# First-stage weights loaded with conversion by GpSimd, and the first block's values behind the second chunk's keys

**Profiler page.** One profiled execution on the slowest core, in us unless ns is written; L12 is line 12 of the kernel. 1 busy time (PEld: TensorE's weight loads), 2 busy tenths in 40 slices (PEclk: granted clock), 3 DMA queues, 4 the chain that ended last, 5 costly groups with the idle time before them and its releaser, 6 DMA issues.

```text
span 1899.1 us, 38612 instructions; the slowest of 8 cores (1885.7 to 1899.1 us)
## 1 busy us (share of the span) xinstructions
PE 1715.6 (90%) x14192; PEld 733.3 (39%) x14192; DVE 556.4 (29%) x832; ACT 1413.6 (74%) x1681; POOL 367.0 (19%) x515
## 2 busy tenths in 40 slices
PE   2799999987999588998999999999989999999997
PEld 1344444432444233433334344333333343334435
DVE  2446666754111011123113031132023131222212
ACT  1356656543333389898999998999999999999991
POOL 0222222322333120012022021121001030212222
PEclk9899999999999779999999999999999999999999
DMA  6773444423444374375477375576426475657694
GB/s 168 212 217 117 163 144 137 138 79 90 152 148 132 93 161 129 111 157 105 118 192 156 102 151 134 154 159 146 120 81 139 118 151 140 137 147 132 160 194 93
DMA packets 273827, 264.89 MB, mean 139 GB/s; under 512 B 102160, under 2 KB 232336, under 8 KB 273520
## 3 DMA queue, kind: packets, MB, share of 16 engines
q1 hardware_dynamic: 166512, 176.38, 32.1%
q0 software_dynamic: 104336, 83.13, 22.3%
q10 hardware_dynamic: 2800, 2.91, 0.6%
HBM read 241.13 MB, written 42.21 MB: 149 GB/s over the span
## 4 chain that ended last, share of the span: by engine, by line
PE 46%; ACT 13%; issue 3%; DMA 1%; DVE 1%; POOL 0%; ACTq 0%; SPq 0%; POOLq 0%; DVEq 0%
PE b_Z L1019 15%; PE b_Z L1062 11%; ACT b_LW L1357 7%; PE b_Z L1093 6%; ACT b_LW L1350 6%; PE b_Z L1053 4%; PE b_Z L1073 4%; PE b_Z L1113 3%; PE b_Z L1104 3%; PE b_Z L1024 1%; DMA b_KT<-kt_d 0%; DMA f_gg<-g_d 0%; DVE b_Oacc L1306 0%; DMA b_V<-v_d 0%; ACT L1352 0%
## 5 line engine op out<-in xcount | busy, mean ns | idle before, releaser
L1350 ACT ACTIVATE b_LW<-b_Z 128x1024 bf16<-128x1024 f32 (+1 forms) x592 | 543.9, 976 | 48.6 <-PE b_Z L1019 25.1
L1357 ACT ACTIVATE b_LW<-b_Z 128x1024 bf16<-128x1024 f32 (+1 forms) x592 | 536.0, 975 | 32.2 <-PE b_Z L1073 19.3
L1019 PE MATMUL b_Z<-b_QT,b_KT 64*128 64x256 bf16 (+1 forms) x4736 | 437.8, 274 | 95.2 <-ACT b_LW L1357 35.8
L1062 PE MATMUL b_Z<-b_LW,b_cb 128*128 128x512 bf16 (+1 forms) x1184 | 297.1, 371 | 0.0
L1019 PEld LDWEIGHTS b_Z<-b_QT,b_KT 64*128 64x128 bf16 x4736 | 149.7, 95 | 364.1 <-issue 347.1
L66 PE MATMUL ps<-xwo,wt 128*128 128x512 bf16 x896 | 201.8, 386 | 14.6 <-DVE fo L529 6.4
L1280 DVE CAST b_CS<-b_Z 128x512 bf16<-128x512 f32 (+1 forms) x127 | 79.2, 624 | 338.6 <-PE b_Z L1053 338.6
L1093 PE MATMUL b_Z<-b_LW,b_V 128*64 128x256 bf16 (+1 forms) x2368 | 163.8, 282 | 5.4 <-DMA b_V<-v_d 3.1
L955 POOL TENSOR_TENSOR f_mg<-f_m 128x512 bf16<-128x512 f32 (+1 forms) x40 | 41.8, 1048 | 626.0 <-DVE f_m L1247 626.0
L1282 DVE TENSOR_TENSOR b_CS<-b_Z,b_base 128x512 bf16<-128x512 f32 x152 | 105.0, 691 | 133.8 <-PE b_Z L1053 133.8
L1062 PEld LDWEIGHTS b_Z<-b_LW,b_cb 128*128 128x128 bf16 x1184 | 92.6, 98 | 120.4 <-issue 56.3
(11 more groups left out here) (103 smaller groups left out, 1445.1 us busy)
## 6 DMA issues: line engine op xcount, KB each, us to landing
b_KT<-kt_d SPq DMA_DIRECT2D x138, 512.0 KB, 4.5
b_V<-v_d SPq DMA_DIRECT2D x69, 512.0 KB, 4.9
xs<-hT SPq DMA_DIRECT2D x15, 2048.0 KB, 13.9
wst<-w_in SPq DMA_DIRECT2D x42, 512.0 KB, 5.2
f_wr<-w_br POOLq DMA_DIRECT2D x37, 256.0 KB, 7.3
v_d<-vo POOLq DMA_DIRECT2D x65, 128.0 KB, 3.2
kt_d<-kto POOLq DMA_DIRECT2D x64, 128.0 KB, 2.0
g_d<-fo POOLq DMA_DIRECT2D x64, 128.0 KB, 2.0
```

What stands on the lines that cost most here:

```text
L1019: ins = e.matmul(z[:, c0 + lo:c0 + 256], lhsT=KT[rh * 64:(rh + 1) * 64, sl, pp * 512 + j * 128:pp * 512 + (j + 1) * 128], rhs=QT[rh * 64:( ...
L1062: ins = e.matmul(cols(z[:, g * 512:(g + 1) * 512], 1, stp["half"]), lhsT=negTri, rhs=cols(LW[:, s % RS, g * 512:(g + 1) * 512], 1, stp["ha ...
L1350: e.activation(out=cols(LW[:, s % RS, x * 1024:(x + 1) * 1024], 2, half), in_=cols(first_pass_bank(x), 2, half), func=AF.Softplus).then_in ...
L1357: e.activation(out=cols(LW[:, s % RS, x * 1024:(x + 1) * 1024], 2, half), in_=cols(second_pass_banks(s)[:, x * 1024:(x + 1) * 1024], 2, ha ...
```

**Starting point.**

| | before |
|---|---|
| median of three runs | 1898.44 us (1895.39 to 1899.79) |
| the profiled execution | 1900.68 us, span 1899.1 us |
| spans of the eight cores | 1885.7 to 1899.1 us |
| TensorE busy | 1715.6 us (90%) |
| ScalarE busy | 1413.6 us (74%) |
| VectorE busy | 556.4 us (29%) |
| GpSimd busy | 367.0 us (19%) |
| `wst` loads | 42 of 512 KB, 5.2 us median from issue to landing |
| converting loads of the second stage (`f_wr`) | 256 KB written each, 7.3 us |

**Task.**

```python
def _layer(x, norm_w, w_in, q_gain, k_gain, sinks, w_branch, w_out, rel_bias):
    xn = _rmsnorm(x, norm_w)
    proj = jnp.einsum('bld,dp->blp', xn, w_in)
    qa, ka, va, za, qbq, kbk, vbv, zb, gates = jnp.split(proj, SPLIT_POINTS, axis=-1)
    oa = stick_breaking(qa, ka, va)
    ob = sliding_window_gqa(qbq, kbk, vbv, q_gain, k_gain, sinks, rel_bias)
    branches = jnp.stack([oa * jax.nn.silu(za), ob * jax.nn.silu(zb)], axis=2)
    y = jnp.einsum('blgc,gcd->blgd', branches, w_branch)
    merged = jnp.sum(jax.nn.sigmoid(gates) * y, axis=2)
    return x + jnp.einsum('bld,de->ble', merged, w_out)
```

**Change tried.** The staging buffers and the 42 casts on VectorE go. GpSimd issues all weight loads from f32 in DRAM to bf16 in SBUF. The first two key weights are waited for before chunk 1's load, which is in two halves; its first half before the value weights are issued; the second value weight before chunk 2's load. The values of chunk 0 are computed after the keys of chunk 1, and chunk 2's sum of squares after the second values group of chunk 1 instead of its first keys group. Window and query weights are issued on GpSimd with chunks 1 and 2. The feature weights get eight buffers instead of three, filled from chunk 6 on.

```diff
-        NW, NT = 3, 3
+        NT = 8
...
-        wst = sb("wst", [128, NW, 8 * 128], F32)
...
         def sync_prog(e):
-            def load_w(i):
-                if i >= NW:
-                    e.wait_ge(w_rdy, i - NW + 1)
-                e.dma_start(out=kc_view(wst[:, i % NW, :], 8),
-                            in_=T.w_in.rearrange("(kc p) c -> p kc c", p=128)[:, :, wcols[i]:wcols[i] + 128]).then_inc(ld_w[i % NW], 16)
-
             def load_x(c):
                 e.wait_ge(xw_rdy, c - 1)
                 e.dma_start(out=cview(xs, c), in_=T.hT.rearrange("(kc p) t -> p kc t", p=128)[:, :, tok0[c]:tok0[c] + ntok[c]]).then_inc(ld_xs[c % 2], 16)
-            for i in range(4):
-                load_w(i)
-            for i in range(4, 8):
-                load_w(i)
+
+            e.wait_ge(ld_w[1], 16)
+            for h in range(2):
+                e.dma_start(out=cview(xs, 1)[:, 4 * h:4 * h + 4, :],
+                            in_=T.hT.rearrange("(kc p) t -> p kc t", p=128)[:, 4 * h:4 * h + 4, tok0[1]:tok0[1] + ntok[1]]).then_inc((ld_x1, ld_xs[1])[h], 16)
+            e.wait_ge(ld_w[5], 16)
             load_x(2)
-            for i in range(8, 11):
-                load_w(i)
             load_x(3)
-            load_w(11)
-            load_w(12)
-            load_x(4)
-            load_w(13)
             e.dma_start(out=BM[:], in_=T.biasM.rearrange("p (i c) -> p i c", i=2)).then_inc(ld_bm, 16)
-            for c in range(5, NC):
+            for c in range(4, NC):
+            def load_w(i, dst, done):
+                e.dma_start(out=dst, in_=T.w_in.rearrange("(kc p) c -> p kc c", p=128)[:, :, wcols[i]:wcols[i] + 128]).then_inc(done, 16)
+
+            def load_f(f):
+                if f >= NT:
+                    e.wait_ge(grp_rdy, grp[("F", f - NT, 3)] + 1)
+                load_w(W_F + f, wtv[f % NT], ld_f[f % NT])
+            for i in range(4):
+                load_w(i, Wkv[:, :, i * 128:(i + 1) * 128], ld_w[i])
+            e.wait_ge(ld_x1, 16)
+            for i in range(4):
+                load_w(4 + i, Wvv[:, :, i * 128:(i + 1) * 128], ld_w[4 + i])
             for c in range(NC):
+                if c == 1:
+                    load_w(W_B, Wkbv, ld_w[W_B])
+                    load_w(W_B + 1, Wvbv, ld_w[W_B + 1])
+                if c == 2:
+                    for i in range(4):
+                        load_w(W_Q + i, Wqv[:, :, i * 128:(i + 1) * 128], ld_w[W_Q + i])
+                if 6 <= c < 6 + NT:
+                    load_f(c - 6)
                 if c >= 1:
 
                     e.wait_ge(xw_rdy, c + 1)
...
-                for bl in range(ntok[c] // 128):
-                    blk = tok0[c] // 128 + bl
-                    e.wait_ge(ev_act, evno[grp[("V", c, bl)]])
-                    e.dma_start(out=T.v_d[:, blk * 512:(blk + 1) * 512], in_=vo[:, bl, :]).then_inc(st_v[bl], 16)
+                for c2 in ((), (0, 1))[c] if c < 2 else (c,):
+                    for bl in range(ntok[c2] // 128):
+                        blk = tok0[c2] // 128 + bl
+                        e.wait_ge(ev_act, evno[grp[("V", c2, bl)]])
+                        e.dma_start(out=T.v_d[:, blk * 512:(blk + 1) * 512], in_=vo[:, bl, :]).then_inc(st_v[bl], 16)
...
+                if f + NT < NF:
+                    load_f(f + NT)
...
                     if c == 0:
-                        e.wait_ge(w_rdy, pp + 1)
+                        e.wait_ge(ld_w[pp], 16)
                     group(("K", c, pp), n, [(Wkv[:, kc, pp * 128:(pp + 1) * 128], xv[:, kc, :]) for kc in range(8)])
                     if pp == 0 and late is not None:
                         headnorm(late)
                         late = None
-                    if pp == 0 and c + 1 < NC:
+                    if pp == (3 if c == 0 else 0) and c != 1 and c + 1 < NC:
                         sumsq(c + 1)
...
-                for bl in range(n // 128):
-                    if c == 0:
-                        e.wait_ge(w_rdy, 8)
-                    group(("V", c, bl), 512, [(xv[:, kc, bl * 128:(bl + 1) * 128], Wvv[:, kc, :]) for kc in range(8)])
-                    if bl in (2, 3) and k is not None:
-                        values(k, bl - 2)
                 if c == 0:
                     continue
                 if c == 1:
-                    e.wait_ge(w_rdy, W_Q)
+                    for i in range(4, 8):
+                        e.wait_ge(ld_w[i], 16)
+                    group(("V", 0, 0), 512, [(cview(xw, 0)[:, kc, 0:128], Wvv[:, kc, :]) for kc in range(8)])
+                for bl in range(n // 128):
+                    group(("V", c, bl), 512, [(xv[:, kc, bl * 128:(bl + 1) * 128], Wvv[:, kc, :]) for kc in range(8)])
+                    if c == 1 and bl == 1:
+                        sumsq(2)
+                    if bl in (2, 3) and k is not None:
+                        values(k, bl - 2)
+                if c == 1:
+                    e.wait_ge(ld_w[W_B], 16)
+                    e.wait_ge(ld_w[W_B + 1], 16)
...
             for f in range(NF):
-                e.wait_ge(w_rdy, W_F + f + 1)
+                e.wait_ge(ld_f[f % NT], 16 * (f // NT + 1))
...
-            def cast_w(i, dst):
-                e.wait_ge(ld_w[i % NW], 16 * (i // NW + 1))
-                e.tensor_copy(out=dst, in_=kc_view(wst[:, i % NW, :], 8)).then_inc(w_rdy, 1)
-
-            def cast_f(f):
-                if f >= NT:
-                    e.wait_ge(grp_rdy, grp[("F", f - NT, 3)] + 1)
-                cast_w(W_F + f, wtv[f % NT])
...
-            for i in range(4):
-                cast_w(i, Wkv[:, :, i * 128:(i + 1) * 128])
             norm_x(0, range(8))
             for pp in range(4):
                 keys_out(0, pp)
-            for i in range(4):
-                cast_w(4 + i, Wvv[:, :, i * 128:(i + 1) * 128])
             norm_x(1, range(8))
-            for c in range(NC):
+            for pp in range(4):
+                keys_out(1, pp)
+            norm_x(2, range(8))
+            for c in range(1, NC):
                 k = unit_of(c)
-                if c == 0:
+                if c == 1:
+                    norm_first(("KB", 1))
+                    window_values(1)
                     continue
...
-            for c in range(2):
-                if c == 1:
-
-                    e.wait_ge(ld_w[2], 16)
-                e.dma_start(out=cview(xs, c), in_=T.hT.rearrange("(kc p) t -> p kc t", p=128)[:, :, tok0[c]:tok0[c] + ntok[c]]).then_inc(ld_xs[c], 16)
+            e.dma_start(out=cview(xs, 0), in_=T.hT.rearrange("(kc p) t -> p kc t", p=128)[:, :, 0:128]).then_inc(ld_xs[0], 16)
...
             rstd(0)
             for part in range(4):
                 squares(1, part)
-            for c in range(NC):
+            rstd(1)
+            for part in range(4):
+                squares(2, part)
+            values_out(0, 0)
+            values_out(1, 0)
+            values_out(1, 1)
+            rstd(2)
+            for bl in (2, 3):
+                values_out(1, bl)
+            for part in range(4):
+                squares(3, part)
+            for c in range(2, NC):
```

More of the change, by code:

```diff
@@ L128, in phase_in @@
         ld_xs = [T.sem("ld_xs%d" % i) for i in range(2)]
-        ld_w = [T.sem("ld_w%d" % i) for i in range(NW)]
+        ld_w = [T.sem("ld_w%d" % i) for i in range(14)]
+        ld_f = [T.sem("ld_f%d" % i) for i in range(NT)]
+        ld_x1 = T.sem("ld_x1")
         cst_rdy, esk_rdy = T.sem("cst_rdy"), T.sem("esk_rdy")
         sq_rdy, psr_rdy, rl_rdy, r_rdy, xw_rdy, xwo_rdy = (T.sem(n) for n in ("sq_rdy", "psr_rdy", "rl_rdy", "r_rdy", "xw_rdy", "xwo_rdy"))
-        w_rdy = T.sem("w_rdy")
         grp_rdy, ev_dve, ev_act = T.sem("grp_rdy"), T.sem("ev_dve"), T.sem("ev_act")
@@ L166, in phase_in @@
                 count_group(("K", c, pp), "d")
-            for bl in range(ntok[c] // 128):
-                count_group(("V", c, bl), "a")
+            for c2 in ((), (0, 1))[c] if c < 2 else (c,):
+                for bl in range(ntok[c2] // 128):
+                    count_group(("V", c2, bl), "a")
             if c >= 1:
@@ L205, in load_x @@
                 e.dma_start(out=cview(xs, c), in_=T.hT.rearrange("(kc p) t -> p kc t", p=128)[:, :, tok0[c]:tok0[c] + ntok[c]]).then_inc(ld_xs[c % 2], 16)
-            for i in range(4):
-                load_w(i)
-            for i in range(4, 8):
-                load_w(i)
+            e.wait_ge(ld_w[1], 16)
[3 more added lines that the diff above has]
+            e.wait_ge(ld_w[5], 16)
             load_x(2)
-            for i in range(8, 11):
-                load_w(i)
             load_x(3)
-            load_w(11)
-            load_w(12)
-            load_x(4)
-            load_w(13)
             e.dma_start(out=BM[:], in_=T.biasM.rearrange("p (i c) -> p i c", i=2)).then_inc(ld_bm, 16)
-            for c in range(5, NC):
+            for c in range(4, NC):
                 load_x(c)
-            for i in range(14, len(wcols)):
-                load_w(i)
             for i in range(4):
@@ L351, in pe_prog @@
```

(54 more changed lines are left out.)

1 line of the change is left out of this document (removed).

**Forecast.** The opening was taken to be bound by latency and supply, not TensorE, with traffic binding later. From 1898.4 us, 17 for the opening and 4 for the feature groups came off, giving 1877 us, range 1869 to 1889.

**After the run.** New time over old: 0.9927, so faster.

The changed kernel takes 1884.23 us (median of six runs, 1879.32 to 1890.65) against 1899.12 us; the ratio is 0.9927 with a 95% interval of 0.9903 to 0.9951. That is 14 us less, inside the stated range of 1869 to 1889, and two thirds of the 21 us that were forecast. Some runs show a lower granted clock on the cores of a die and take up to 7% longer; they count in the medians, and in no ratio, interval or range of this document. In the experiments' sessions the kernel before had medians of 1903.69 to 1908.14 us, so kernels are compared by their ratios to it and not by their times. The profiled execution is the slowest of the six, with a span of 1889.1 us on core 6.

What follows compares the result with a forecast made beforehand.

Steps and rivals of the forecast that it cites:

- the opening: Start of the first stage: weights landing converted and ordered by landings bring earlier keys, then traffic binds; net 17 us.
- The feature term: Start of the feature groups: prefetched weights remove about 4 us.
- the wait for the first cast and a slow group behind it: Start of the feature groups: TensorE waits 3.34 us for a cast, then runs eight matmuls in 2.40 us instead of 1.89.
- full keys: First full chunk's keys start near 37: 50.85 less the 6.29 wait, 3.57 of zeroth values, some 4 of late transfers.
- the sum of squares: In the opening, the row sum comes after eight us of keys and six of values from 37, and takes 1.9.
- keys of the second full chunk at 61: After keys, values, 1.9 us of sum and about 7 of normalization, these keys start near 61, 18 to 19 us earlier.
- a stall of 2.01 us: TensorE's stall at 95.82 grows by 1 or 2 us, as fourth query weights and fourth chunk land together.
- GpSimd's issue: Issuing a converting load costs GpSimd 0.917 us, with 42 loads spread over the first stage, mostly hidden.
- the values' 3.57 us: Zeroth chunk's values go behind the first full chunk's keys, which therefore start 3.57 us earlier.

**Why the prediction was right in sum and wrong in its terms.**

**The main cause of the measured gain is the feature weights, not the opening.** With only the 28 feature weights changed to GpSimd's converting loads, and the opening left as before, the kernel took 1883.82 us, a ratio of 0.9876 (0.9856 to 0.9896). With only the opening changed it took 1905.75 us, a ratio of 1.0003 (0.9985 to 1.002). The whole change has 0.9927 (0.9903 to 0.9951), not better than its feature part alone. The largest piece of the gain whose cause is known, 8.6 us of the 19.3 by which the features alone shorten the first stage, is that a weight load no longer goes out just ahead of the four stores that the next evictions wait for. The kernels were measured in different sessions, each beside the kernel before.

**The feature term was forecast at 4 us, and is 15 to 19.** It is 19.3 us of the first stage where the features alone were changed, and 15.0 us of what the whole change gave behind the opening. The forecast counted the wait for the first cast and a slow group behind it. That part was right: the first feature eviction came 4.3 us earlier with the features alone. What it left out is the loop of the first five feature groups. There VectorE evicts into four buffers that it may reuse once their stores have landed, and GpSimd issues four stores at once, behind the window output's store. Before, the cast of the next weight ended just as these stores were issued, and with it freed a staging buffer, so a 512 KB load went out on SyncE's queue at that moment. GpSimd's and VectorE's rows of the kernel before:

```profile
437.32 2.13 POOL L254 DMA_DIRECT2D qt_d<-fo  x4
```

```profile
436.34 0.68 DVE L376 CAST wt<-wst 128x1024 bf16<-128x1024 f32 x1
442.18 1.29 DVE L529 TENSOR_SCALAR fo<-ps 128x512 bf16<-128x512 f32 x2 [5.15 <-DMA qt_d<-fo]
```

That load went out at 437.11 and landed at 441.69, and the four stores, issued from 437.32 on, landed right behind it, from 442.01 to 442.98; VectorE waited 5.15 us. It was the same in the next two groups: the loads landed at 454.50 and 468.04, and the first stores at 454.82 and 468.35. The stores took 4.6 us (median) to land. The cast itself, 0.68 us at 436.34, ended before that wait began and lies hidden in front of it. In the changed kernel GpSimd issues the load behind the four stores, they land in 2.5 us, and from the first to the seventeenth feature eviction it takes 42.0 us instead of 49.3. With that load moved directly ahead of the stores on GpSimd's queue, and nothing else, the stores took 3.9 to 5.9 us on the eight cores, the stretch 52.1 us, and the kernel 1901.43 us in a single run, which lies inside the range of the kernel before in that session (1898.22 to 1906.78): hardly anything of the gain was left. With the loads on SyncE's queue and the casts put back into the changed kernel, the stretch took 49.3 us and the stores 4.0 to 4.6 us. So it is the place of the load among the stores, not the time of the casts and not the eight buffers; the run with the features alone had three. That a load on SyncE's own queue delays GpSimd's stores is read from the landings; no run moved that load alone. With the features alone the first stage is 19.3 us shorter: 4.3 at the first feature eviction, 8.6 in the loop up to the seventeenth, 1.5 in the later groups, and 4.9 in the passage to the second stage. There all wait for the DRAIN that closes GpSimd's first stage; it took 8.89 us before and 3.66 with the features alone, and why it is shorter stays open.

**The opening was forecast at 17 us, and gave 6.4 by the fourth full chunk.** The first steps held: full keys started at 37.71 (forecast 37), the sum of squares at 52.23 (51 by the forecast's steps). The step that failed is the next, keys of the second full chunk at 61 (the forecast's terms add up to 60): they started at 68.53 on core 6, and in the mean of the cores their first eviction came 9.4 us earlier than before where 18 to 19 were forecast. Two evictions waited for stores, 9.47 and 8.23 us, because small stores stood behind 256 KB weight loads on GpSimd's own queue; the second of these waits held TensorE for 4.31 us, where the forecast had a stall of 2.01 us grow by 1 or 2. The forecast had priced GpSimd's issue (0.917 us a load) and the engines' load, and not the place of stores in that queue. With the query weights issued one chunk later the second of these waits was gone and the stores landed within 2 to 5 us of their issue, though a chunk load was in flight beside the first of them; other stores beside a chunk load alone took 5.4 to 6.4 us, and the key stores behind the query weights 18 to 25. The Trainium skill's page "DMA: Bandwidth & Descriptors", section "Queues, rings and completion order", says that on each engine descriptors are consumed in ring order, and that an engine goes round the queues that have work packet by packet; by that rule, stores on GpSimd's queue wait for what is ahead of them there, and the traces agree: eight stores issued over 16 us landed within 2.3 us of each other, behind the last weight.

**The first of the two waits was no price by itself.** With a buffer of its own for the zeroth chunk's values the wait for the store went, and TensorE waited 5.80 us for the same evictions because the next chunk's squares, whose data landed at 49.99, stood ahead of them. The keys of the fourth full chunk came 2.3 us earlier, not clear of the scatter between executions, which is up to 3 us for this marker. With the zeroth values back ahead of the first full keys those came 5.9 us earlier: there they use time in which TensorE waited for the chunk, and none that it later lacks. The forecast took the reordering as a gain of the values' 3.57 us; by this run it costs the first stage 5.7 us. The kernel's time did not show it (0.9902, 0.9868 to 0.9936), as the second stage took 1252.4 us there.

**What the opening gave, the second stage took.** Its code is unchanged, and its length went from 1243.0 us to 1248.3 in the changed kernel and 1250.0 with the opening alone. Over the eight kernels profiled, more time at the 1.2 GHz clock goes with a longer stage (78.7 us and 1243.0, 85.2 and 1244.6, 94.2 and 1248.3, 100.0 and 1252.4), with small exceptions; a straight line through the eight gives 0.35 us for each us. One place shows that the clock makes the length. Between the 911th and the 941st of the 1184 activations that ScalarE runs on attention tiles in this stage, about 940 us behind its start, each of the 47 core traces (of 64) with a low-clock stretch there is 1.3 to 1.5 us longer than the kernel before, and each of the 17 without one is the same within 0.1 us. The low clock is there on none of the eight cores before and on all eight in the changed kernel; so it is at the transition near 865 us, which costs 1.4 us in the mean. The clock falls where a batch of softplus turns into one of exponentials or back and TensorE idles about 2.2 us, at some of these transitions and not at others. The same transition on core 3, before and then changed, in busy time by stretch (granted clock, DMA share and GB/s at the end), on TensorE and on ScalarE:

```profile
1590.00:1610.00 20.00, 17.57 (x193) 7.88 (x191) 3.68 (x7) 17.15 (x23) 2.23 (x3) 1.00 0.57 159
```

```profile
1595.84 0.29 PE L1019 MATMUL b_Z<-b_QT,b_KT 64*128 64x128 bf16 x4 [2.20 <-ACT b_LW L1357]
```

```profile
1598.09 1.09 ACT L1350 ACTIVATE b_LW<-b_Z 128x512 bf16<-128x512 f32 x2 [0.39 <-PE b_Z L1024]
```

```profile
1568.00:1588.00 20.00, 17.64 (x180) 7.80 (x177) 2.99 (x7) 15.68 (x22) 2.21 (x3) 0.91 0.52 142
```

```profile
1573.22 0.39 PE L1033 MATMUL b_Z<-b_QT,b_KT 64*128 64x128 bf16 x4 [2.20 <-ACT b_LW L1371]
```

```profile
1576.93 1.08 ACT L1364 ACTIVATE b_LW<-b_Z 128x512 bf16<-128x512 f32 x2 [1.86 <-PE b_Z L1038]
```

TensorE idles the same 2.20 us ahead of both; behind that the clock stayed at 1.00 before, and fell in the changed kernel, where ScalarE then waited 1.86 us instead of 0.39. It is no accident of one execution: with the opening alone the mean granted clock lay between 0.956 and 0.961 in ten runs, and at 0.962 to 0.965 in nine runs of the kernel before beside them. What decides at which transitions the clock falls stays open: of the six kernels with a changed opening, the one with a separate buffer for the zeroth values has 81.0 us of low clock in the second stage and the others 94 to 101. Its mean granted clock was 0.964 to 0.967 in four runs and that of the changed kernel 0.963 to 0.964 in six, so this goes with the program and not with the execution; how a buffer can do it is not shown. The Trainium skill's page "TensorE: Matmul & The Clock Gate", section "Part 1: The HAM clock gate", says that the count of slow matmuls of one and the same kernel depends on the phase of the activity monitor at the kernel's start. The trace agrees in part at most: transitions do fall on either side, but at the two named above all eight cores fell on the same side, before and after, and ten runs lay close together, so a phase that differs from run to run does not explain it.

**Two misses cancelled.** Of the first stage's 21.4 us the opening gave 6.4 where 17 were forecast, and all that follows 15.0 where 4 were forecast, so the first stage came out at the sum that was forecast, and the 5.3 us of the second stage and the larger spread between cores took the rest. That the forecast landed in its range is luck, by two opposite misses, and says nothing for its steps.

**What to carry to other kernels.**

A queue that carries stores which free buffers should not carry bulk loads ahead of them: issue the load right behind the stores, whatever engine's queue it is on, and ask of each load what it will stand beside or ahead of when it goes out. A wait in a trace is a price only if nothing else ends close to it; the next wait in line is to be read from the same rows before its removal is counted. And a change that has two halves in two places is worth a run of each half, since here one half carried the whole gain and the other none.

**What the runs showed of the hardware that was not expected.**

- A 128 KB store on GpSimd's queue landed in 2.0 to 2.5 us when nothing stood ahead of it, in 4.1 to 4.6 us beside a 512 KB load of SyncE's queue, in 5.4 to 6.4 us beside a 2 MB load of that queue, and 25 us after its issue (72.44 to 97.56) behind four converting loads of 256 KB each with 2 MB loads in flight beside them.
- One low-clock stretch behind a 2.2 us idle of TensorE costs the untouched second stage 1.3 to 1.5 us at one transition and 0.7 to 2.6 us at another, and the stage's length differs by up to 9 us between kernels that share its code (1243.0 to 1252.4).
- From the last eviction of the first stage to the first load issued in the second it takes 9.64 us before and with the opening alone, 6.87 in the changed kernel and 4.42 with the features alone, on each of the eight cores alike. Nearly all of it is GpSimd's closing DRAIN (8.89 and 8.88, 6.11 and 3.66 us). What makes this instruction long stays open.
